# Branch A's bias matrix built by TensorE from shifted one-hot tables instead of by a trip through DRAM

### What is the reference?

```python
def window_rel_bias(rel_bias):                      # rel_bias (32 buckets, 8 heads)
    j = jnp.arange(CHUNK)[:, None]                  # 64 queries
    m = jnp.arange(A_WIN)[None, :]                  # 128 keys
    rel = m - (A_WIN_CHUNKS - 1) * CHUNK - j
    b = rel_bias[t5_bucket(rel)]
    b = jnp.transpose(b, (2, 0, 1)).astype(jnp.float32)
    return b.reshape(A_KV_HEADS, A_GROUP, CHUNK, A_WIN)
...
scores = jnp.where(valid, scores + window_rel_bias(rel_bias)[None, None], NEG)
```

### Which lines change?

The one-hot table is read from DRAM four times, each copy shifted by one column, onto 4 x 32 partitions (`shifted`), and the bias table four times (`bias_rows`). GpSimd clears a block-diagonal matrix and fills its four blocks. TensorE adds, in one bank, the mask row (keys on partitions) and 16 products of a 128-column stretch of `shifted` with the block-diagonal matrix, each of which gives the bias of four queries for all heads. ScalarE evicts the bank to `biasT` after the second of its eight activations of u. The scores' bank gets eight products of `biasT` with the identity in place of two with the flip matrix. The vector's product and eviction, both trips of the scratch tensor and the flip matrix' load are gone.

```diff
+SHIFTS = P // BUCKETS
+WIDTH = REL - SHIFTS + 1
...
-        bucket = sb("bucket", [BUCKETS, A_HEADS + REL], att)
-        bvec = sb("bvec", [A_HEADS, REL], att)
-        hank = sb("hank", [CHUNK + 1, A_HEADS, WIN], att)
-        flips = sb("flips", [CHUNK + 1, CHUNK], att)
+        shifted = sb("shifted", [P, WIDTH], att)
+        bias_rows = sb("bias_rows", [P, A_HEADS], att)
+        bias_diag = sb("bias_diag", [P, SHIFTS, A_HEADS], att)
+        mask_row = sb("mask_row", [1, A_HEADS, WIN], att)
+        biasT = sb("biasT", [P, A_HEADS, CHUNK], att)
...
         def _(pool):
+            pool.memset(bias_diag[:], 0.0).then_inc(diag_clear, 1)
...
-            pool.wait_ge(bvec_done, 1)
-            pool.dma_start(scratch, bvec[:]).then_inc(scratch_out, 16)
-
-            pool.wait_ge(scratch_out, 16)
-            pool.dma_start(hank[0:CHUNK, :, :], bass.AP(scratch.tensor, 0, [[1, CHUNK], [REL, A_HEADS], [1, WIN]])).then_inc(hankel_in, 16)
+            pool.wait_ge(xown_done, 2)
+            pool.wait_ge(diag_clear, 1)
+            pool.wait_ge(bucket_in, 32)
+            for n in range(SHIFTS):
+                if n:
+                    pool.wait_ge(diag_done, n)
+                rows_n = slice(n * BUCKETS, (n + 1) * BUCKETS)
+                pool.tensor_copy(bias_diag[rows_n, SHIFTS - 1 - n, :], bias_rows[rows_n, :]).then_inc(diag_done, 1)
...
-            act.dma_start(bucket[:], buckets).then_inc(bucket_in, 16)
+            pitch = A_HEADS + REL
             act.dma_start(krt[:], trig_mask).then_inc(tables_in, 16)
-            act.dma_start(flips[:], flip).then_inc(tables_in, 16)
-            act.dma_start(hank[CHUNK:CHUNK + 1, :, :], mask_a).then_inc(tables_in, 16)
+            act.dma_start(shifted[:], bass.AP(buckets.tensor, A_HEADS, [[1, SHIFTS], [pitch, BUCKETS], [1, WIDTH]])).then_inc(bucket_in, 16)
+            act.dma_start(bias_rows[:], bass.AP(buckets.tensor, 0, [[0, SHIFTS], [pitch, BUCKETS], [1, A_HEADS]])).then_inc(bucket_in, 16)
+            act.dma_start(mask_row[:], mask_a).then_inc(tables_in, 16)
...
+                if k == 1:
+
+                    act.wait_ge(bias_full, 1)
+                    nc.scalar.activation(biasT[:].rearrange("p h q -> p q h"), bank[5][:].rearrange("p (q h) -> p q h", q=CHUNK),
+                                         ACT.Copy).then_inc(bias_done, 1)
...
-                    dve.wait_ge(bvec_full, 1)
-                    nc.vector.tensor_copy(bvec[:], bank[5][0:A_HEADS, 0:REL]).then_inc(bvec_done, 1)
...
-            pe.wait_ge(bucket_in, 16)
-            mm(bank[5][0:A_HEADS, 0:REL], bucket[:, 0:A_HEADS], bucket[:, A_HEADS:A_HEADS + REL], start=True, stop=True).then_inc(bvec_full, 1)
...
+            pe.wait_ge(tables_in, N_TABLES)
+            pe.wait_ge(diag_done, SHIFTS)
+            mm(bank[5][:], mask_row[0:1, 0, :], ones[0:1, :].unsqueeze(1).broadcast_to([1, S // P, P]), start=True, stop=False,
+               skip_group_check=True)
+            for n in range(CHUNK // SHIFTS):
+                first = CHUNK - SHIFTS * (n + 1)
+                last = mm(bank[5][:, n * SHIFTS * A_HEADS:(n + 1) * SHIFTS * A_HEADS], shifted[:, first:first + WIN],
+                          bias_diag[:].rearrange("p n h -> p (n h)"), start=False, stop=True, skip_group_check=True)
+            last.then_inc(bias_full, 1)
...
-                    pe.wait_ge(bvec_done, 1)
+                    pe.wait_ge(bias_done, 1)
...
-            pe.wait_ge(hankel_in, 16)
-            pe.wait_ge(tables_in, N_TABLES)
-            for par in range(2):
-                mm(bank[3][par * T:(par + 1) * T, :], flips[:], hank[:, par * A_GROUP:(par + 1) * A_GROUP, :], start=True, stop=False,
-                   skip_group_check=True)
+            pe.wait_ge(bias_done, 1)
+            for g in range(A_GROUP):
+                for par in range(2):
+                    mm(bank[3][par * T:(par + 1) * T, g * WIN:(g + 1) * WIN], biasT[:, par * A_GROUP + g, :], ident, start=g == 0, stop=False,
+                       skip_group_check=True)
```

More of the change, by code:

```diff
@@ L49 @@
 ROW = 2 * B_ROPE + 1
+SHIFTS = P // BUCKETS
+WIDTH = REL - SHIFTS + 1
+assert CHUNK % SHIFTS == 0 and CHUNK - SHIFTS + WIN <= WIDTH
 RING = 12
@@ L211, in layer @@
         ident = lane[:, L_IDENT:N_LANE]
-        scratch = nc.dram_tensor("bias_scratch", (A_HEADS, REL), F32, kind="Internal").ap()
         c_in, rows_in, lane_in, bucket_in, tables_in = (sem(n) for n in ("c_in", "rows_in", "lane_in", "bucket_in", "tables_in"))
@@ L217, in layer @@
         xown_done = sem("xown_done")
-        scratch_out, hankel_in, out_done = sem("scratch_out"), sem("hankel_in"), sem("out_done")
+        out_done = sem("out_done")
         slab_in = [sem(f"slab_in{s}") for s in range(RING)]
@@ L223, in layer @@
             sem(n) for n in ("set_done", "c_full", "c_sig", "c_silu", "csb_done", "mod1_done", "gs2_done"))
-        bvec_full, bvec_done, gate_bias = sem("bvec_full"), sem("bvec_done"), sem("gate_bias")
+        diag_clear, diag_done, bias_full, bias_done, gate_bias = (
+            sem(n) for n in ("diag_clear", "diag_done", "bias_full", "bias_done", "gate_bias"))
         gains_full, gains_done, fold_done, xh_full, xh_done = (
@@ L287, in slab @@
             return ring[:, at % RING, 0:ORDER[at][2]]
-        N_TABLES = 16 * 3
+        N_TABLES = 16 * 2
         SET = 7
```

### Where does the old version spend its time?

How to read it: one execution, slowest core, us unless ns; L and a number is a source line. 1 busy time by engine, 2 the same in 40 slices (tenths; PEclk the granted TensorE clock), 3 DMA queues, 4 the chain that set the end, 5 groups by cost and what they waited for, 6 DMA issues and landing times.

```text
span 264.2 us, 2245 instructions; the slowest of 8 cores (261.5 to 264.2 us)
## 1 busy us (share of the span) xinstructions
PE 202.2 (77%) x867; PEld 77.8 (29%) x867; DVE 86.6 (33%) x184; ACT 50.9 (19%) x96; POOL 4.0 (2%) x15
## 2 busy tenths in 40 slices
PE   0799299999999899999628594896656676766575
PEld 0234123344433435466302121221111222211124
DVE  0064999522032839894161203110100020100004
ACT  1346122242554213330200004100000000100000
POOL 2100010000000000000000000000000000000000
PEclk9999569999999999999968889599999999999999
DMA  6999999999999999999999999999999999999981
GB/s 162 286 346 352 321 358 316 322 355 345 339 339 321 314 330 329 344 342 330 347 350 344 354 344 345 340 327 319 325 356 338 344 349 334 355 341 347 345 296 60
DMA packets 13725, 85.93 MB, mean 325 GB/s; under 512 B 1638, under 2 KB 2318, under 8 KB 5137
## 3 DMA queue, kind: packets, MB, share of 16 engines
q1 hardware_dynamic: 13252, 85.27, 95.4%
q0 software_dynamic: 112, 0.27, 0.5%
q10 hardware_dynamic: 350, 0.25, 0.4%
HBM read 85.50 MB, written 0.27 MB: 325 GB/s over the span
## 4 chain that ended last, share of the span: by engine, by line
DMA 47%; PE 40%; DVE 6%; ACT 4%; issue 1%; SPq 0%; ACTq 0%
PE bank L737 14%; DMA ring<-w_out 12%; DMA ring<-w_ffn_up 12%; DMA ring<-w_down_end 11%; DMA ring<-w_down 10%; PE bank L778 3%; PE bank L748 3%; PE bank L777 3%; DMA V<-in_rows 3%; PE bank L776 2%; DVE u L560 2%; PE bank L819 2%; PE bank L820 2%; PE bank L874 1%; PE bank L744 1%; PE bank L930 1%
## 5 line engine op out<-in xcount | busy, mean ns | idle before, releaser
L737 PE MATMUL bank<-ring,u 128*64 128x512 f32 (+2 forms) x288 | 65.6, 572 | 18.4 <-DMA ring<-w_ffn_up 9.6
L534 DVE CUSTOM_DVE_ANT_0 junk<-ring,csilu,lane 128x1024 f32<-128x1024 f32 x32 | 41.0, 1281 | 11.7 <-DMA ring<-w_ada 11.2
L737 PEld LDWEIGHTS bank<-ring,u 128*64 128x64 f32 x288 | 24.4, 140 | 56.5 <-issue 20.1
L737 PE MATMUL bank<-ring,fT 128*64 128x512 f32 (+1 forms) x136 | 21.6, 450 | 10.6 <-DMA ring<-w_down 10.2
L714 DVE TENSOR_TENSOR sg<-sg,bank 128x512 f32<-128x512 f32 (+1 forms) x3 | 1.9, 642 | 52.7 <-ACT sg L511 52.7
L513 ACT ACTIVATE fT<-bank 128x512 f32<-128x512 f32 (+1 forms) x3 | 1.7, 562 | 75.7 <-PE bank L1024 75.7
L737 PE MATMUL bank<-ring,csb 128*64 128x512 f32 x64 | 15.5, 605 | 0.0
L737 PEld LDWEIGHTS bank<-ring,fT 128*64 128x64 f32 x136 | 8.1, 136 | 23.5 <-DMA ring<-w_down 12.0
L776 PE MATMUL bank<-ring,u 128*128 128x256 f32 x16 | 6.6, 500 | 5.2 <-DVE grow L564 5.2
L737 PE MATMUL bank<-ring,oAT 128*64 128x512 f32 x16 | 5.3, 815 | 6.9 <-DMA ring<-w_br 6.9
L386 ACT ACTIVATE u<-u,mod,gs 128x512 f32<-128x512 f32 x8 | 6.5, 814 | 20.6 <-DVE gs L541 19.9
(11 more groups left out here) (181 smaller groups left out, 183.2 us busy)
## 6 DMA issues: line engine op xcount, KB each, us to landing
ring<-w_ada SPq DMA_DIRECT2D x16, 1024.0 KB, 17.8
ring<-w_down SPq DMA_DIRECT2D x9, 1024.0 KB, 29.4
ring<-w_gate SPq DMA_DIRECT2D x8, 1024.0 KB, 18.0
ring<-w_ffn_gate SPq DMA_DIRECT2D x8, 1024.0 KB, 32.9
ring<-w_ffn_up SPq DMA_DIRECT2D x8, 1024.0 KB, 32.6
ring<-w_ga SPq DMA_DIRECT2D x4, 1024.0 KB, 10.9
ring<-w_gb SPq DMA_DIRECT2D x4, 1024.0 KB, 12.0
ring<-w_br SPq DMA_DIRECT2D x4, 1024.0 KB, 20.7
```

The source lines that it names most:

```text
L534: product = nc.vector.tensor_tensor_reduce(out=junk[:], in0=w[:, n * D:(n + 1) * D], in1=csilu[:], scale=1.0, scalar=bcol[:, b_at + at + k ...
L737: last = mm(dst[half * T:(half + 1) * T, 0:n], left, w[:, half * n:(half + 1) * n], start=start, stop=stop)
```

### How long did it take before?

| what | value |
|---|---|
| time, median of 3 | 268.22 us |
| profiled execution, span of the slowest core (7) | 264.2 us |
| spans of all cores | 261.5 to 264.2 us |
| DMA moved, mean rate | 85.93 MB, 325 GB/s |
| PE busy | 202.2 us (77%) |
| DVE, ACT, POOL busy | 86.6, 50.9, 4.0 us |

### What happened to the run time?

Slower: a run takes 3.4% more time than it did.

The changed kernel takes 276.74 us (median of 6 runs, 276.24 to 278.13), the kernel before 267.71 us (6 runs). The ratio is 1.0335 with a 95% interval of 1.0312 to 1.0358: 3.3% slower, outside the predicted range of 266.3 to 269.0 us. The spans of the cores are 269.3 to 274.6 us, against 261.5 to 264.2 us.

The account below looks back on a forecast made before the run. The prediction took the weight stream on the DMA engines to bound the kernel: 1.2 us removed less 0.65 us added, about 0.55 us less, with TensorE shifts staying in slack. It forecast 267.6 us, range 266.3 to 269.0.

Parts of the forecast that it names:

- The weight stream bounds the kernel, and a microsecond of TensorE is worth nothing: Whole kernel: DMA engines 98 to 101% busy from 20 us, so TensorE time saved is spent waiting for the next slab.
- a ring of 12 slabs: Weight slab buffers: their slack was to absorb a key projection starting between 0 and 2.5 us later.
- They start at 26.7 us.: Added bias products on TensorE: start in a 5.2 us gap before the key projection, ending when the gains are copied.
- The added rows priced by their share of the engines: DMA engines: 160 more packets, about 4 ns each of the joint time, add 0.65 us.
- 7.8 us at most, probably 5: TensorE ahead of the key projection: time of the 32 weight loads of the 16 small bias products.
- the 244 ns: TensorE: time of one 128 x 128 weight load, used to price the small products' 32 loads.
- keep the clock up: Small products keep TensorE occupied where granted clock averages 0.74; first two of eight key projection steps may run at full clock.
- given back: Key projection: its first steps at full clock return about as much as its 0 to 2.5 us later start.
- about 0.55 us less: Whole kernel: net gain, 1.2 us of removed scratch trips minus 0.65 us for added rows.
- The software queue's two trips: Scratch tensor's traffic, 0.27 MB, 2.0% of 16 engines over 60 us: removing it saves 1.2 us.
- The strongest way to the other side: Products take 7.8 us, key projection ends 2.6 us later, slabs release late, stream pauses: 270.3 us; slower by over 0.5%: 0.11.

### Why was the prediction wrong?

**The weight stream bounds the kernel, and a microsecond of TensorE is worth nothing.** Right only for about 1 us around what TensorE had to do before. With the table transfers moved ahead of the weights, leaving 15 of the 16 small bias products out let the key projection end 1.4 us sooner and changed 265.57 us to 265.21 only. The slack is of that size and not what a ring of 12 slabs suggests. Beyond it a later key projection made the kernel longer one for one: against the kernel with early tables, the changed kernel ends its key projection 10.5 us later and takes 11.2 us more, and with the products in the middle of the key projection it was 6.8 us and 7.4 us.

**"They start at 26.7 us."** This start of the added bias products is the step that failed, and it is the main cause of the slower time: their inputs had not landed. The prediction priced the new products and took their inputs as given. The change put them ahead of the key projection in TensorE's program order, behind two tables in a new form (replicated rows on 128 partitions), where the old product had read one small table that landed 4.8 us after its issue. The new ones landed at 29.1 to 31.9 us, TensorE stood idle from 23.0 to 35.4 us on the slowest core (5.2 us of idle time stood here in the kernel before), the products then took 9.0 us, the key projection began 12.0 us later on average and the weight stream stood still for 11.5 of the 20 us from 50 to 70. With the four table transfers ahead of the weights, and nothing else changed, the kernel took 265.57 us and not 276.74: the whole loss. With the tables late and one product left of 16 it took 269.86 us: the wait alone, after the 5.2 us gap, costs about 2.5 us, and it leaves the products no gap, which is the other 6 to 7 us.

**The added rows priced by their share of the engines.** "About 4 ns each", 0.65 us in all, was a figure of throughput; what counted was when the last row landed. The tables are 100 KB, and the queue they use took 0.4% of the engines' time before and after. They are late because each is one transfer whose outermost step is the four copies. Cut into four transfers of 32 rows each, with the same rows on the same queue, they landed at 17.6 to 20.0 us and the kernel took 267.97 us. Why one transfer is slower is inferred. In the changed kernel the queue moved 54 packets in 5 us beside 239 of the weights'. On four engines, an estimate, that would be 13.5 against 15 on each, turn by turn. How many engines a transfer used is in no view, but the packets up to 40 us, 344 with two table transfers and 464 with eight for the same 322 rows, come out exactly if each transfer has one packet more on each of its engines, four for the one form and 16 for the other. The Trainium skill, DMA: Bandwidth & Descriptors, section "Rules for kernel authors", says that an outermost dimension of fewer than 16, such as a leading broadcast of c copies, confines a transfer to at most c engines. The measured rates and these counts agree with that.

**The products' own time: "7.8 us at most, probably 5".** In the changed kernel they took 7.04 us, and 9.0 with the mask row's product, at the 333 ns of a weight load at half clock; the 244 ns taken from another line's loads was no upper bound. The prediction also hoped that they would keep the clock up. They do the opposite. Placed in the middle of the key projection, after some 7 us of it at full clock, they were followed by a fall of the granted clock from 1.00 to 0.50, on seven of eight cores within 3 us of their start, while TensorE was busy all the time, and the kernel took 272.94 us. With early tables the key projection began at a granted clock of 0.50, as it had in the kernel before, and took 21.0 us on average against 21.2, so next to nothing was given back.

**The gain: "about 0.55 us less".** Right in sign and too small. With the tables ahead of the weights, the change is worth 0.7% (0.9929, interval 0.9906 to 0.9951), or 1.9 us; moving the small transfers in the kernel before brought nothing (1.0006). With the tables in eight transfers on ScalarE's queue nothing of the gain is left (1.0026). The software queue's two trips took 4.7 to 7.1% of the 25 us from 35 to 60, 1.2 to 1.8 us, as the prediction had it or a little more. The term that was off is the 0.65 us put against it for added rows: over the first 40 us the second queue's share went from 2.0 to 2.3% on average, 0.13 us. What the 1.9 us are made of was not tested.

**The strongest way to the other side** named the right chain (late key projection, late release, pause of the stream), but fed it 2.6 us of products where the wait and the products together made the key projection 12.0 us late, and so gave 270.3 us.

### What carries over to other kernels?

When a change moves work forward in an engine's program order, look up when each input lands, small tables first, before pricing the work: an in-order engine turns the latest input into a delay of everything behind it. Small tables that are wanted early belong ahead of the bulk stream on its own queue (265.57 us here), or else in transfers whose outermost step is their rows, 32 here, and not a few copies: the form with four copies outermost landed 12 us later beside a full stream. Short products go where the engine would idle: in a busy stretch they cost their own length, and here the clock of their neighbour too.

### What did the runs show of the hardware?

- TensorE's clock fell from 1.00 to 0.50 (2.4 to 1.2 GHz) in back-to-back products of 32 columns with 128 x 128 weight loads, although PE and PEld were busy 2.00 of each 2 us from 44 to 48 us. The Trainium skill, TensorE: Matmul & The Clock Gate, section "Part 1: The HAM clock gate (the "warmup" mystery)", ties the clock to how busy the engine has been; by the profile's busy time this trace does not agree.
- One GpSimd copy of 32 x 8 took 0.18 us while VectorE was idle (four in 0.92 us at 14.3 us) and up to 1.68 us beside VectorE's products of two SBUF operands (four in 3.49 us at 31.8 us). The Trainium skill, SBUF — State Buffer, section "Who interferes with whom", says that a VectorE instruction with two inputs in SBUF contends with a GpSimd instruction that reads SBUF; copies of up to 1.68 us beside VectorE instructions of 1.28 us agree.
- A table of 4 KB in 128 rows of 32 bytes, with four copies as its outermost step, issued at 2.1 us, landed at 31.6 us. In the kernel before, ScalarE's queue had moved all but 2 of its first 206 packets, 0.18 MB, by 10 us; in the changed kernel it moved 344 for 0.24 MB, the last after 30 us.
